# The sample part's state update cut into sixteen steps and interleaved with the rest of the sample work

### What does this kernel compute?

```python
h = rms_norm(x) ; q, k, v, z_a, z_s, xbc, dt_raw, g = split(h @ w_in)
o_a = window_attention_decode(q, k, v, cache_k, cache_v, sinks)   # 128 cached keys + 8 new
# ssd_scan, per sequence, with h0 = state_ssm
states = einsum('bclgn,bclgh,bclghp->bcghpn', Bs, decay_to_end * dts, xs)
h_last = h0 * chunk_decay + states                    # the state update
y = y_diag + einsum('bclgn,bcghpn,bclgh->bclghp', Cs, h0, exp(a_cs))   # second: the term of the old state
merged = sigmoid(g_a) * (o_a * silu(z_a)) @ w_attn + sigmoid(g_s) * norm(y * silu(z_s)) @ w_ssd
y = x + merged @ w_out
```

### What does the change do?

The state update becomes sixteen steps (`sst`), one for each sequence, and its decay factors (`cdall`) a step ahead of them. In each of four groups of the sample tile stand: half of the group's transposed-state term, one `sst`, the other half, four times (attention of a sequence, a gate step, an `sst`), and the group's y. The buffers of the halves become four and move to `Sb`, `hT1`, `mT` and `xin1`; the masked copy `CM` of the state term moves from `gT` (two copies) to half of `xbcT` (one copy); the attention's cache buffers move from `Eb` to `xn`. The gates no longer wait for the last stores, and SyncE no longer waits for the end of attention before it loads states. The two copies of old cache rows are issued in prompt tiles 4 and 6 instead of behind the sample's convolution.

```diff
         if g == 3:
-            if t == SMP:
-                turns.append([('sstate', t, 0)])
-            elif not more:
+            if t != SMP and not more:
...
+def sample_turns():
+
+    t = SMP
+    ssd, gates, attn = ssd_turns(t), gate_turns(t), attn_turns(t)
+    z, qk = z_turns(t), qk_turns(t)
+    turns = [ssd[0], z[0], ssd[1], z[1], ssd[7], z[2], ssd[8], z[3], [('cdall', t, 0)]] + qk[0:2] + z[4:8] + ssd[2:7] + qk[2:] + z[8:12]
+    for g in range(4):
+        sst = [[('sst', t, 4 * g + i)] for i in range(4)]
+        turns += [[('spre', t, g, 0)], sst[0], [('spre', t, g, 1)]]
+        for i in range(4):
+            turns += [attn[4 * g + i], gates[4 * g + i]] + (sst[i:i + 1] if i else [])
+        turns += ssd[9 + 5 * g:14 + 5 * g]
+    return turns + [[('gtanh', t, i)] for i in range(4)] + ssd[29:] + tail_turns(t)
+
...
     if t == SMP:
-        turns = z_turns(t) + [[('spre', t, g)] for g in range(4)] + qk_turns(t) + attn_turns(t) + ssd_turns(t) + gate_turns(t) + [[('gtanh', t, i)] for i in range(4)] + tail_turns(t)
-        return out + place([[('scin', t, 0)]], t, 0.001, 0.001) + place(turns, t, 0.34, 1.0)
+        return out + place([[('scin', t, 0)]], t, 0.001, 0.001) + place(sample_turns(), t, 0.34, 1.0)
...
-        return [('cdall', t, 0)] + [('sst', b, h) for b in range(NB) for h in range(4)]
+    if k == 'spre':
+        return [s[0:3]] if s[3] == 0 else []
+    if k == 'sst':
+        return [('sst', s[2], h) for h in range(4)]
...
-        Bm = [P[:, 0:512] for P in Pt]
+        Bm = [P[:, 0:512] for P in Pt[2:4]]
...
-        kcs = [Eb[0][:, 2 * i:2 * i + 2, :] for i in range(2)]
-        vcs = [Eb[1][:, 2 * i:2 * i + 2, :].rearrange("p a b -> p (a b)").rearrange("p (g d) -> p g d", g=4) for i in range(2)]
+        kcs = [xn[:, i * 256:(i + 1) * 256].rearrange("p (r j) -> p r j", r=2) for i in range(2)]
+        vcs = [xn[:, 512 + i * 256:768 + i * 256].rearrange("p (g d) -> p g d", g=4) for i in range(2)]
...
-        CM = [gT[:].rearrange("p a b -> p (a b)")[:, i * 2048:(i + 1) * 2048].rearrange("p (b l) -> p b l", b=NB) for i in range(2)]
-        units = [gT[:].rearrange("p a b -> p (a b)")[:, 0:2048], gT[:].rearrange("p a b -> p (a b)")[:, 2048:4096],
-                 qT[:].rearrange("p a b -> p (a b)")[:, 0:2048]]
-        unit = [u.bitcast(F32).rearrange("p (c n) -> p c n", c=8) for u in units]
+        CM = xbcT[:, 0:16, 128:256]
+        CMd = xbcT[:].rearrange("p a b -> p (a b)")
+        units = [Sb[:], hTw[1][:].rearrange("p a b -> p (a b)")[:, 0:2048], mT[:].rearrange("p a b -> p (a b)")]
+        unit = [u.bitcast(F32).rearrange("p (c n) -> p c n", c=8) for u in units] + [xin[1][:].rearrange("p (c n) -> p c n", c=8)]
...
-                    open_bank(u, b)
-                    for bb in range(NB):
+                    _, _, g, part = s
+                    bk, b, u = bank(s[0:3])
+                    if part == 0:
+                        pe.wait_ge(s_cm, 2 * g + 3)
+                        open_bank(u, b)
+                    for bb in range(8 * part, 8 * part + 8):
                         x = g * NB + bb
                         pe.wait_ge(ld_h0[x % 8], 16 * (x // 8 + 1))
-                        i = T.matmul(bk[:, 0:512], lhsT=CM[g % 2][:, bb, :], rhs=h0b[x % 8], start=(bb == 0), stop=(bb == NB - 1))
+                        i = T.matmul(bk[:, 0:512], lhsT=CM[:, bb, :], rhs=h0b[x % 8], start=(bb == 0), stop=(bb == NB - 1))
                         i.then_inc(s_h0 if bb < NB - 1 else full[b], 1)
                 elif k == 'asmp':
                     bb = s[2]
@@ -884,23 +899,25 @@
...
-                elif k == 'sstate':
+                elif k == 'cdall':
...
-                    for bb in range(NB):
-                        pe.wait_ge(s_bm, bb + 1)
-                        for q4 in range(4):
-                            bk, b, u = bank(('sst', bb, q4))
-                            open_bank(u, b)
-                            for k4 in range(4):
-                                ci = q4 * 4 + k4
-                                i = T.matmul(bk[:, k4 * 128:(k4 + 1) * 128], lhsT=dxe[:, ci * 128:(ci + 1) * 128],
-                                             rhs=Bm[bb % 2][:, (ci // 4) * 128:(ci // 4 + 1) * 128], start=True, stop=True)
-                            i.then_inc(full[b], 1)
+                elif k == 'sst':
+                    bb = s[2]
+                    pe.wait_ge(s_bm, bb + 1)
+                    pe.wait_ge(s_dx, (t * 2) * 2 + 2)
+                    for q4 in range(4):
+                        bk, b, u = bank(('sst', bb, q4))
+                        open_bank(u, b)
+                        for k4 in range(4):
+                            ci = q4 * 4 + k4
+                            i = T.matmul(bk[:, k4 * 128:(k4 + 1) * 128], lhsT=dxe[:, ci * 128:(ci + 1) * 128],
+                                         rhs=Bm[bb % 2][:, (ci // 4) * 128:(ci // 4 + 1) * 128], start=True, stop=True)
+                        i.then_inc(full[b], 1)
...
-                elif k == 'sstate':
+                elif k == 'cdall':
...
+                elif k == 'sst':
+                    bb = s[2]
                     _, cb_, cu = bank(('cdall', t, 0))
                     dve.wait_ge(free[cb_], fcount[cb_, cu])
-                    for bb in range(NB):
-                        if bb >= 2:
...
+                        ui = (bb * 2 + q4 // 2) % 4
+                        uu = (bb * 2 + q4 // 2) // 4 + 1
+                        c0 = q4 * 4
+                        bk, b, u = bank(('sst', bb, q4))
+                        hv = unit[ui][:, (q4 % 2) * 4:(q4 % 2) * 4 + 4, :]
+                        x = (bb * 4 + q4) * 2
+                        dve.wait_ge(ld_u[ui], 16 * uu)
+                        V.tensor_tensor(out=hv, in0=hv, in1=cdall[:, c0:c0 + 4, bb:bb + 1].to_broadcast([128, 4, 128]), op=ALU.mult).then_inc(s_h, 1)
+                        dve.wait_ge(full[b], u)
+                        dve.wait_ge(s_h, x + 1)
...
+                            pool.wait_ge(full[b], u)
+                            pool.wait_ge(s_y, 3 * (n_g(t - 1, 1, 3) + 1))
+                            G.memset(CM, 0.0).then_inc(s_cm, 1)
+                            pool.wait_ge(s_cm, 1)
+                            pool.wait_ge(s_silu, t * 24 + 24)
+                        else:
+                            _, b, u = bank(('spre', t, g - 1))
+                            pool.wait_ge(full[b], u)
+                        src = xbcT[:, 20 + g, 0:128]
+                        G.tensor_copy(out=CMd[:, 128:128 + 15 * 264].rearrange("p (b x) -> p b x", b=15)[:, :, 0:8], in_=src[:, 0:120].rearrange("p (b x) -> p b x", b=15)).then_inc(s_cm, 1)
+                        G.tensor_copy(out=CMd[:, 4088:4096], in_=src[:, 120:128]).then_inc(s_cm, 1)
+                    for bb in range(8 * part, 8 * part + 8):
                         x = g * NB + bb
...
+                    if (t, c) == (4, 1):
+                        Y.dma_start(out=kws[:, 0:120, :], in_=ck_d[:, 8:128, :]).then_inc(st_misc, 16)
+                    if (t, c) == (6, 1):
+                        Y.dma_start(out=vws[:, 0:120, :], in_=cv_d[:, 8:128, :]).then_inc(st_misc, 16)
...
-                elif k == 'sstate':
-                    _, b, u = bank(('wo', t - 1, 1, 1))
-                    sp.wait_ge(free[b], fcount[b, u])
-                    _, b, u = bank(('as_s', t, NB - 1, 1))
-                    sp.wait_ge(full[b], u)
...
                     def load_unit(x):
-                        ui, uu = x % 3, x // 3
+                        ui, uu = x % 4, x // 4
                         if uu:
                             sp.wait_ge(st_u[ui], 16 * uu)
                             sp.wait_ge(ld_u[ui], 16 * uu)
                         Y.dma_start(out=unit[ui], in_=ss_d[x // 2, (x % 2) * 1024:(x % 2 + 1) * 1024, :].rearrange("(c p) n -> p c n", p=128)).then_inc(ld_u[ui], 16)
-                    load_unit(0)
-                    load_unit(1)
-                    for x in range(2 * NB):
-                        if x + 2 < 2 * NB:
-                            load_unit(x + 2)
-                        sp.wait_ge(s_h, 4 * x + 4)
-                        Y.dma_start(out=sss[x // 2, (x % 2) * 1024:(x % 2 + 1) * 1024, :].rearrange("(c p) n -> p c n", p=128), in_=unit[x % 3]).then_inc(st_u[x % 3], 16)
+                    if k == 'cdall':
+                        _, b, u = bank(('wo', t - 1, 1, 1))
+                        sp.wait_ge(free[b], fcount[b, u])
+                        sp.wait_ge(s_Sb, n_st(t - 1, 1, 3))
+                        for x in range(3):
+                            load_unit(x)
+                    else:
+                        for x in (2 * s[2], 2 * s[2] + 1):
+                            if x + 3 < 2 * NB:
+                                load_unit(x + 3)
+                            sp.wait_ge(s_h, 4 * x + 4)
```

(78 more changed lines are left out.)

### Where does the old version spend its time?

The page is one execution under the profiler, slowest core; times in us unless marked ns, Lnnn a source line. Parts: engine busy times, 40 slices in busy tenths (PEclk is TensorE's granted clock), DMA queues, the critical chain, the costliest instruction groups (busy, mean ns, idle before and its releaser), DMA issues.

```text
span 3137.1 us, 64080 instructions; the slowest of 8 cores (3105.3 to 3137.1 us)
## 1 busy us (share of the span) xinstructions
PE 2413.9 (77%) x19730; PEld 1616.0 (52%) x19730; DVE 2096.7 (67%) x4601; ACT 1503.2 (48%) x3529; POOL 325.2 (10%) x587
## 2 busy tenths in 40 slices
PE   3467889898989888989898888989898986554114
PEld 2235556666665656556566565656565664313113
DVE  4257677877787877767778787877778684103543
ACT  2145455656565655555656565655565554203000
POOL 1001011010100000011000000101010100252000
PEclk9789999999999999989999999999999997855556
DMA  7777876564646554646465655655564553893466
GB/s 151 162 172 218 205 245 242 177 233 180 234 171 238 180 211 160 234 143 233 177 232 175 226 187 211 208 195 196 202 216 162 192 196 129 262 155 60 128 173 215
DMA packets 192159, 602.92 MB, mean 192 GB/s; under 512 B 36836, under 2 KB 113636, under 8 KB 131720
## 3 DMA queue, kind: packets, MB, share of 16 engines
q0 software_dynamic: 95840, 502.91, 50.3%
q1 hardware_dynamic: 95992, 95.94, 9.5%
HBM read 572.32 MB, written 70.39 MB: 205 GB/s over the span
## 4 chain that ended last, share of the span: by engine, by line
PE 37%; DVE 21%; DMA 20%; issue 13%; ACT 7%; DVEq 1%; SPq 1%; POOL 1%; ACTq 0%; POOLq 0%
PE bank L580 15%; DMA wbf<-wbuf 8%; PE bank L672 6%; DMA sss<-gT 4%; PE bank L663 3%; PE bank L834 2%; DMA ynT<-sssmT 2%; DVE yt L1437 2%; PE bank L645 2%; PE bank L844 2%; DVE yt L1432 2%; DMA sss<-qT 2%; DMA wbuf<-wbf 2%; DVE o L1374 2%; DVE S L1454 1%
## 5 line engine op out<-in xcount | busy, mean ns | idle before, releaser
L580 PE MATMUL bank<-hT,wbuf 128*128 128x259 bf16 (+2 forms) x5504 | 733.9, 281 | 61.7 <-DMA wbuf<-wbf 15.5
L1353 DVE SCALAR_TENSOR_TENSOR acc<-bank,prm_sb,acc 128x256 f32<-128x256 f32 x1152 | 550.1, 482 | 269.3 <-ACT acc L1014 187.7
L580 PEld LDWEIGHTS bank<-hT,wbuf 128*128 128x128 bf16 x5504 | 527.9, 101 | 223.2 <-issue 97.2
L1571 POOL DMA_DIRECT2D wbuf<-wbf x416 | 220.7, 531 | 2422.3 <-PE bank L580 1279.0
L672 PE MATMUL bank<-wbuf,hT 128*128 128x512 bf16 x1056 | 255.0, 386 | 23.5 <-DMA wbuf<-wall 16.2
L1014 ACT ACTIVATE acc<-bank,prm_sb 128x256 f32<-128x256 f32 x384 | 180.1, 472 | 179.1 <-PE bank L580 179.0
L834 PE MATMUL bank<-ynT,wbuf 128*128 128x256 bf16 (+1 forms) x2176 | 254.5, 271 | 10.1 <-DMA wbuf<-wbf 6.4
L834 PEld LDWEIGHTS bank<-ynT,wbuf 128*128 128x128 bf16 x2176 | 203.7, 98 | 46.7 <-issue 14.6
L1030 ACT ACTIVATE xbcT<-acc,prm_sb 128x256 bf16<-128x256 f32 (+1 forms) x408 | 199.6, 493 | 26.0 <-DVE acc L1353 26.0
L1125 ACT ACTIVATE gT<-bank 128x256 bf16<-128x256 f32 (+1 forms) x272 | 101.9, 378 | 220.8 <-DMA sss<-gT 195.4
L1093 ACT ACTIVATE Eb<-bank 128x512 bf16<-128x512 f32 x264 | 151.1, 601 | 78.9 <-PE bank L769 75.5
(11 more groups left out here) (226 smaller groups left out, 4582.0 us busy)
## 6 DMA issues: line engine op xcount, KB each, us to landing
wbuf<-wbf POOLq DMA_DIRECT2D x416, 1024.0 KB, 7.1
xin<-xp SPq DMA_DIRECT2D x64, 512.0 KB, 6.8
wbuf<-wall POOLq DMA_DIRECT2D x26, 1024.0 KB, 9.8
wbf<-wbuf POOLq DMA_DIRECT2D x26, 1024.0 KB, 11.4
yp<-sttr SPq DMA_DIRECT2D x64, 256.0 KB
gT<-sssm SPq DMA_DIRECT2D x22, 512.0 KB, 4.8
sss<-gT SPq DMA_DIRECT2D x22, 512.0 KB, 5.6
qT<-sssm SPq DMA_DIRECT2D x10, 512.0 KB, 4.8
```

Of the source, the lines that this page charges most:

```text
L580: i = T.matmul(bk[:, 0:n], lhsT=wbuf[ws][:, kc, cj * 128:(cj + 1) * 128], rhs=src[:, kc, 0:n], start=(kc == 0), stop=(kc == 7))
L1353: V.scalar_tensor_tensor(out=a, in0=src, scalar=w, in1=a, op0=ALU.mult, op1=ALU.add).then_inc(s_taps, 1)
L1571: G.dma_start(out=wbuf[w][:], in_=wbf[g] if t else wall[g]).then_inc(ld_w[w], 16)
```

### How fast was the old version?

| | |
|---|---|
| time, three runs | 3362.3 us median, 3147.86 to 3370.86 us |
| the profiled execution: time / span | 3139.27 us / 3137.1 us |
| span of the eight cores | 3105.3 to 3137.1 us |
| PE / VectorE / ScalarE / GpSimd busy, share of the span | 77% / 67% / 48% / 10% |
| DMA | 602.92 MB, mean 192 GB/s |

### What did the forecast say?

The last 417 us run as successive parts, none filling the chip, the state update bound by its stores. 25 + 202 + 45 + 15 + 30 = 317 us, 100 us less: from 3148 to 3050 us, range 2990 to 3115.

### Faster or slower?

The kernel now needs 3.6% less time.

The kernel after takes 3039.35 us. Its ratio to the kernel before is 0.9641, with a 95% interval of 0.9611 to 0.9671; the median span of a die's cores goes from 3119.4 and 3123.1 us to 3020.5 and 3023.1 us. (Some timed runs of either kernel had a die at a lower clock and are left out of every ratio; the others took 3143.68 to 3147.86 us before and 3023.29 to 3039.35 us after.)

What follows compares the result with a forecast made beforehand.

Steps and rivals of the forecast that it cites:

- What bounds the update: State update: SyncE waits for store x-1, loads its buffer, then stores x; a fourth buffer leaves the 6.3 us spacing.
- The spacing of a store: State update: each half state starts about 6.3 us after the one before, so 32 take 202 us.
- The terms of the sum: From 2720 us: 25 before first step, 202 stores, 45 cast loads, 15 y, 30 tail; 317 us, 100 us less.
- In front of the first step: Sample part from 2720 us: segments, dxe and cdall before the first update step, about 25 us.
- 45 us for the loads that share the DMA engines: Sample part: cast loads' 112 us of DMA work share engines with stores, which adds an estimated 45 us.
- 15 us for y between the groups: Sample part: y between the four groups adds 15 us to the sum.
- The tail: End of the kernel, behind the state update: 30 us in the sum.
- The step that failed: the copies: Two cache copies move under the prompt tiles, leaving the stretch before 2720 us a few microseconds shorter.
- "At most about 137 us can be won": Last 417 us: share times length gives 280 us of DMA work, so at most about 137 us can be won.
- The way to no gain: Cast loads, weight loads and stores collide; stores land in 9 us, 109 us more, about 3157 us; within 2% had 0.18.

### Why was the prediction right, and which step of it failed?

**The cause.** The kernel got 3.6% faster because the sample part of each core, 417 us of stages that stood one behind the other and each left most of the chip idle, became 304 us. Three parts make up these 113 us, each set apart by a kernel of its own (medians of the eight cores, from GpSimd's memset, which opens the transposed-state term, to the end):

| kernel | memset to end, us | step |
|---|---|---|
| before | 416.8 | |
| before, with only the two cache copies moved under prompt tiles 4 and 6 | 395.2 | -22 |
| after, with the state update in one piece at the end | 349.3 | -46 |
| after | 304.1 | -45 |

First, the copies no longer run beside the first transposed-state loads. Second, the state term, attention, gates and y run interleaved, and the gates are out of the tail: with the update in one piece at the end 20.2 us are left behind the last store, where 31.3 were. Third, the update's stores run beneath all of these. The second row against the third also holds the fourth buffer, the early loads of states and the moved buffers, and these were not taken apart. Against all this the head, from the sample tile's normalisation to the memset, grew to 145 to 146 us in every kernel with the new order, from 138 to 140; q and parts of the scan have moved ahead of the memset, and which of them costs it is open. So a little of the 46 us is only work moved across the mark: counted from the normalisation the three steps are 21, 40 and 45 us. The times of the whole kernels give 26 us for the first step and 63 us for the last, with 20 us of uncertainty on the last, so its share is two fifths of the gain by the traces and may be more.

**What bounds the update: right.** The prediction said that SyncE waits for the store of x-1, loads into its buffer and only then stores x, and that a fourth buffer leaves this as it is. With four buffers and the update in one piece at the end the stores start 5.6 us apart, with three buffers 5.8 us. With the store issued ahead of that load, the stores of the kernel before spanned 137.9 us instead of 178.6, and those of the kernel after 203.6 instead of 244.1. In the chain of the kernel before, the issue of the load (L1743, 0.37 us) stands between two stores, with no wait for the arithmetic:

```profile
2971.91 0.37 SPq L1743
...
2972.37 5.57 DMA sss<-gT
```

The Trainium skill, page "DMA: Bandwidth & Descriptors", section "Anatomy of one DMA — SWDGE (gpsimd) path", says that a DMA engine does not wait on semaphores and that any such wait takes place on the issuing sequencer before dispatch; the trace agrees on SyncE, where a finished state sat until the 5.75 us landing of the store ahead was over, and its own store was issued 0.6 us behind that.

**The spacing of a store: a little high.** The prediction took 6.3 us from two neighbouring stores and made 202 us of 32 of them. Over all 31 gaps the median core of the kernel before has a mean of 5.8 us, 178.6 us in all; on the slowest core, which the two were read from, it is 6.1 us.

**The terms of the sum.** In front of the first step the prediction had 25 us; the first store came 33 us behind the memset. It put 202 us of stores, 45 us for the loads that share the DMA engines and 15 us for y between the groups, 262 us; the stores spanned 244 us. Without the transposed-state loads past the eighth the stores spanned 196.9 us, so these loads cost 47 us, as estimated. The 15 us for y were put down as a pause between the groups, and that pause is not there: in the kernel after, no store was issued more than 1.5 us behind the landing of the one ahead, and most 0.6 us. The rest of the interleaved work adds 23 us in another way, by letting the stores land later (their landings add up to 190 us without those loads, and to 170 us where the update runs by itself at the end). The tail took 27.5 us for 30. The sum of 317 us met 304, and 3050 us met 3039; that it came so near owes something to luck, since the stores alone were put 28 us too high (202 against 174) and their other additions 10 us too low.

**The step that failed: the copies.** The prediction let the two cache copies leave the stretch ahead of the memset a few microseconds shorter. That stretch did not get shorter (140 us with the copies moved alone, 138 before; 146 after). The copies were issued on SyncE within 5 us of the first transposed-state loads, which GpSimd issues behind its weight loads, and their cost stood behind the memset, in the 95 us that the prediction booked as the state term: the slowest such load landed after 39.6 us on core 5, and after 12.8 us with the copies moved. The 1 MB weight load just ahead of them took 40.4 us to land, and 15.0 us with the copies moved. This move is worth 22 us. The prediction's 100 us came out near the mark although it put down as overlap what is in part a transfer out of the way. The Trainium skill, page "DMA: Bandwidth & Descriptors", section "Issuing engines are not separate DMA queues", says that transfers started by SyncE and GpSimd run on the same sixteen DMA engines and interleave; the trace agrees, with a copy of one queue holding back the loads of the other by 27 us.

**"At most about 137 us can be won": not a bound.** It came from 280 us of DMA work, the share of busy DMA engines times the length of each stretch. Part of that work was the copies, and the share of a stretch can pass 1 (it was 1.18 in the state term). With the store put ahead of the load as well, memset to end took 265.4 us, 151 us less than before.

**The way to no gain: too dark.** It had the stores landing in 9 us throughout. On the slowest core they landed in 6.9 us at the median and 13.7 us at worst, in 7.8 us on average. Its 109 us were also added to a sum that already held 45 us for the same later landings; without that double count it would have come to about 3112 us, a gain of 1%.

**My first account of the result also fell.** I expected that putting the update back in one piece would return the time to 3120 us or more. It came to 3085 us: the overlap of the update is 45 us by the traces, two fifths of the gain, and the other parts were already there.

### What carries over to other kernels?

When a queue issues a load that must wait for an earlier store's landing, and behind it a store whose data are ready, put the store first: two statements exchanged gave 1.2% in the kernel before, and another 1.1% on top of the large rearrangement. Before stages are interleaved, ask of each why it does not fill the chip; here one was bound by the order of one queue, and another was held up by two large copies beside its first loads, and both could be had alone. A stretch at a DMA share of 0.88 may still be bound by waits: look at whether the chain goes from landing to landing, not at the share.

### What did the runs show of the hardware that was not expected?

- Which transfer goes first changes how soon it lands. The 512 KB stores of the kernel before landed after 5.3 to 5.6 us (medians, by core) when a 512 KB load had been issued just ahead of each, and after 3.5 to 3.7 us when they were issued ahead of the load; the loads went from 4.3 to 4.8 up to 5.0 to 5.2 us.
- Two 1.9 MB copies from memory to memory, landing in 20.5 and 32.3 us on core 5, held back 128 KB loads of another queue by about as long as the copies themselves (39.6 against 12.8 us for the slowest), and the 1 MB weight load ahead of those by as much (40.4 against 15.0 us). The loads were issued by GpSimd, the copies by SyncE.
- The same copies under the prompt tiles, where the page shows a DMA share of 0.5 to 0.7, cost nothing that the tiles' start times show (2.6 us between the kernels' medians before them and 2.7 us after them).
